# Attention heads of a hybrid block: sums with ones as weights, one product with the values for both directions, second scores in another bank

## The edit

The sums over partitions use 32 columns of ones as weights and the 128 data columns as moving operand; each of four such products fills 32 partitions of the bank. VectorE adds the part of its head, picked by a column of zeros and ones (`V_PICK`), to an accumulator, which TensorE transposes once after the last head. The scores of the second direction go to the bank of the gates (`GT[0]`) and wait for the gate's reader in place of `evacuate(0)`. The masked scores of both directions are added on VectorE and put side by side with the `far` blocks in one tile `mix`, so that each of the two value blocks is multiplied once with 256 columns (`from_tokens`); the products with the states stay one for each direction (`from_state`). `from_tokens` stands after five of the eight steps of the last projection, where `outputs(1)` stood after six.

```diff
+V_NSP, V_PSP, V_LBV, V_OML, V_PICK = 16, 18, 20, 21, 22
+NV = 23
...
+        scores = [AB, GT[0]]
...
+        state_0, near_0, far_0, far_1, near_1, state_1 = range(6)
+        mix = at(o, 6, P)
...
+            TOKENS_AT = KT - 3
...
-            def mod_sums(dst, picks, rows_):
-
-                n = picks.shape[1]
+            def mod_sums():
+
                 for m in range(4):
-                    i = mm(dst[:, n * m:n * m + n], rows_[:, P * m:P * m + P], picks, start=True, stop=True)
+                    i = mm(OB[32 * m:32 * m + 32, 0:P], ones[:, 0:32], wmod[:, 0, P * m:P * m + P], start=True, stop=True)
                 return i
...
                     if d == 0:
                         pe.wait_ge(S("orms_out"), last(h))
                     else:
-                        pe.wait_ge(S("att_out"), this(h, 0))
+                        pe.wait_ge(S("rg_out"), this(h, 1))
                     for t in range(2):
                         s = slice(P * t, P * t + P)
-                        mm(AB[:, s], e2[d][:, s], e1[d][:, s], start=True, stop=True)
+                        mm(scores[d][:, s], e2[d][:, s], e1[d][:, s], start=True, stop=True)
...
-                def outputs(d):
+                def from_state(d):
                     if d == 0:
                         pe.wait_ge(S("mod_out"), this(h))
                     pe.wait_ge(S("att_out"), this(h, d))
-                    for t in range(2):
-                        s = slice(P * t, P * t + P)
-                        mm(OB[:, s], vv[:, t, :], att[d][:, t, :], start=d == 0 and t == 0, stop=False,
-                           skip_group_check=True)
-                    key, s = (0, slice(P, T)) if d == 0 else (1, slice(0, P))
-                    mm(OB[:, s], vv[:, key, :], far[d][:, 1, :], start=False, stop=False, skip_group_check=True)
                     pe.wait_ge(S("q0_out"), this(h, d))
-                    mm(OB[:, 0:T], far[d][:, 0, :], q0[d], start=False, stop=d == 1,
+                    mm(OB[:, 0:T], mix[:, (state_0, state_1)[d], :], q0[d], start=d == 0, stop=d == 1,
                        skip_group_check=True).then_inc(S("inter_mm"), 1)
+
+                def from_tokens():
+                    pe.wait_ge(S("att_out"), this(h, 1))
+                    pe.wait_ge(S("v_out"), this(h))
+                    for t, first_block in enumerate((near_0, far_1)):
+                        mm(OB[:, 0:T], vv[:, t, :], mix[:, first_block:first_block + 2, :].rearrange("p a b -> p (a b)"),
+                           start=False, stop=False, skip_group_check=True)
...
-                mod_sums(OB, ones[:, 0:1], wmod[:, 0, :]).then_inc(S("mod_mm"), 1)
+                mod_sums().then_inc(S("mod_mm"), 1)
                 attention(1)
-                outputs(0)
+                from_state(0)
                 loaded("gb")
-                down_k(PJ[0][:, 0:T], W("gb"), h_x, end=KT - LATE)
-                outputs(1)
-                down_k(PJ[0][:, 0:T], W("gb"), h_x, first=KT - LATE).then_inc(S("gb_mm"), 1)
+                down_k(PJ[0][:, 0:T], W("gb"), h_x, end=TOKENS_AT)
+                from_tokens()
+                from_state(1)
+                down_k(PJ[0][:, 0:T], W("gb"), h_x, first=TOKENS_AT).then_inc(S("gb_mm"), 1)
...
+            pe.wait_ge(S("kdT_out"), this(HEADS - 1, 0))
+            pe.transpose(TB[:, 0:P], mod_acc, ident[:]).then_inc(S("mod_rows"), 1)
...
                 def evacuate(d):
                     dve.wait_ge(S("zero_set"), 1)
                     dve.wait_ge(S("att_mm"), this(h, d))
-                    dve.wait_ge(S("inter_mm"), last(h, d))
+                    dve.wait_ge(S("inter_mm"), last(h, 1))
                     dve.copy_predicated(att[d], causal[d][:].bitcast(u32).unsqueeze(1).to_broadcast([P, 2, P]),
-                                        AB[:, 0:256].rearrange("p (a b) -> p a b", a=2))
-                    cp(far[d].rearrange("p a b -> p (a b)"), AB[:, 256:512]).then_inc(S("att_out"), 1)
+                                        scores[d][:, 0:256].rearrange("p (a b) -> p a b", a=2))
+                    out_blocks = slice(state_0, far_0 + 1, 2) if d == 0 else slice(far_1, state_1 + 1, 2)
+                    i = cp(mix[:, out_blocks, :], scores[d][:, 256:512].rearrange("p (a b) -> p a b", a=2))
+                    if d == 1:
+                        link(i)
+                        i = tt(mix[:, near_0:near_1 + 1:near_1 - near_0, :], att[0], att[1], ALU.add)
+                    i.then_inc(S("att_out"), 1)
...
                 dve.wait_ge(S("mod_mm"), this(h))
-                tt(modB[:, bass.ds(h * 4, 4)], OB[:, 0:4], par2[:, bass.ds(h * 4 + 16, 4)], ALU.add).then_inc(S("mod_out"), 1)
+                dve.wait_ge(S("mod_out"), last(h))
+                stt(mod_acc, OB[:, 0:P], col(V_PICK), mod_acc, ALU.mult, ALU.add).then_inc(S("mod_out"), 1)
...
+            dve.wait_ge(S("mod_rows"), 1)
+            by_part = lambda v: v.rearrange("p (h m) -> p m h", m=4)
+            link(tt(by_part(modB[:]), TB[:, 0:P].rearrange("p (m r) -> p m r", m=4)[:, :, 0:HEADS], by_part(par2[:, 16:48]), ALU.add))
             link(ts(aff2, aff2, 1.0, None, ALU.add))
```

More of the change, by code:

```diff
@@ L58 @@
 V_CW, V_CB, V_BA, V_BX, V_LAM, V_LB, V_HG, V_N1, V_N2 = 0, 4, 5, 7, 9, 11, 13, 14, 15
-V_NSP, V_PSP, V_LBV, V_OML = 16, 18, 20, 21
-NV = 22
+V_NSP, V_PSP, V_LBV, V_OML, V_PICK = 16, 18, 20, 21, 22
+NV = 23
 SLOT = 4096
@@ L181, in build @@
         o += 1024
-        kdT, att, far = ([at(o + 256 * (2 * j + d), 2, P) for d in range(2)] for j in range(3))
-        o += 6 * 256
+        kdT, att = ([at(o + 256 * (2 * j + d), 2, P) for d in range(2)] for j in range(2))
+        o += 4 * 256
+        state_0, near_0, far_0, far_1, near_1, state_1 = range(6)
+        mix = at(o, 6, P)
+        o += 6 * P
         by128, by64, q0 = ([at(o + 256 * (2 * j + d), T) for d in range(2)] for j in range(3))
@@ L206, in build @@
         fin_g = at(A_MG, D)
+        mod_acc = at(A_T + 11600, P)
         modT = at(A_T + 11264, P)[0:4 * KT]
@@ L650, in attention @@
                         r = CH * (key % 4)
-                        mm(AB[r:r + CH, CH * query:CH * query + CH], e4[d][:, CH * key:CH * key + CH],
+                        mm(scores[d][r:r + CH, CH * query:CH * query + CH], e4[d][:, CH * key:CH * key + CH],
                            e3[d][:, CH * query:CH * query + CH], start=True, stop=True)
@@ L656, in attention @@
                         r = CH * (key % 4)
-                        mm(AB[r:r + 2 * CH, CH * query:CH * query + 2 * CH], by64[d][:, CH * key:CH * key + 2 * CH],
+                        mm(scores[d][r:r + 2 * CH, CH * query:CH * query + 2 * CH], by64[d][:, CH * key:CH * key + 2 * CH],
                            by64[d][:, CH * query:CH * query + 2 * CH], start=True, stop=True)
                     key, query = (0, P) if d == 0 else (P, 0)
-                    mm(AB[:, 384:512], by128[d][:, key:key + P], by128[d][:, query:query + P], start=True, stop=True)
+                    far_at, state_at = ((3, 2), (2, 3))[d]
+                    mm(scores[d][:, P * far_at:P * far_at + P], by128[d][:, key:key + P], by128[d][:, query:query + P], start=True, stop=True)
                     pe.wait_ge(S("kdT_out"), this(h, d))
@@ L663, in attention @@
                     for t in range(2):
-                        i = mm(AB[:, 256:384], kdT[d][:, t, :], vv[:, 2 + t, :], start=t == 0, stop=t == 1)
+                        i = mm(scores[d][:, P * state_at:P * state_at + P], kdT[d][:, t, :], vv[:, 2 + t, :], start=t == 0, stop=t == 1)
                     i.then_inc(S("att_mm"), 1)
-                def outputs(d):
+                def from_state(d):
                     if d == 0:
@@ L754, in turn_mod @@
             def turn_mod():
-                pe.wait_ge(S("mod_rows"), 1)
+                pe.wait_ge(S("mod_rows"), 2)
                 pe.wait_ge(S("orms_out"), this(HEADS - 1))
@@ L1127, in _ @@
                 A(s_gb[:, h, :], PJ[0][:, 0:T], ACT.Sigmoid).then_inc(S("gb_out"), 1)
-            act.wait_ge(S("mod_rows"), 2)
+            act.wait_ge(S("mod_rows"), 3)
             A(modT, bank[6][0:4 * KT, 0:P], ACT.Copy).then_inc(S("mod_rows"), 1)
-            act.wait_ge(S("mod_rows"), 3)
+            act.wait_ge(S("mod_rows"), 4)
             act.dma_start(mod_dram.rearrange("(a p) -> a p", p=P), modT).then_inc(S("mod_rows"), 16)
-            act.wait_ge(S("mod_rows"), 19)
+            act.wait_ge(S("mod_rows"), 20)
             act.dma_start(gate1, mod_dram[None, 0:D].to_broadcast([P, D])).then_inc(S("mod_in"), 16)
@@ L1265, in _ @@
             dve.memset(zeros[:], 0.0)
+            dve.memset(mod_acc, 0.0)
             link(dve.memset(eps_t[:], EPS))
             dve.wait_ge(S("ident_set"), 1)
+            dve.tensor_reduce(par[:, V_PICK, :], ident[:].rearrange("p (m r) -> p r m", m=4)[:, 0:HEADS, :], AX.X, ALU.add)
             dve.wait_ge(S("ssq_out"), 4)
@@ L1327, in _ @@
             dve.wait_ge(S("zero_set"), 1)
-            N_STEP = 20
+            N_STEP = 21
```

(2 more changed lines are left out.)

## The computation

```python
mx = jnp.split((sc @ w_mod[l] + b_mod[l])[:, None, :], 6, axis=-1)      # the last 4 of 6 parts: in the head loop
...
def step(s, inp):                                   # one chunk of 32 tokens of one head and direction
    qc, kc, vc, lcc = inp
    ltot = lcc[:, :, -1:, :]
    s_new = jnp.exp(lcc[:, :, -1, :])[..., None] * s + jnp.einsum('bhck,bhcv->bhkv', kc * jnp.exp(ltot - lcc), vc)
    lmid = lcc[:, :, CHUNK // 2:CHUNK // 2 + 1, :]
    o_inter = jnp.einsum('bhck,bhkv->bhcv', qc * jnp.exp(lcc), s)
    att = jnp.einsum('bhck,bhsk->bhcs', qc * jnp.exp(lcc - lmid), kc * jnp.exp(lmid - lcc))
    att = jnp.where(mask, att, 0.0)
    return s_new, o_inter + jnp.einsum('bhcs,bhsv->bhcv', att, vc)
...
for rev, f_x, f_c in ((False, ffx_cm, ffc), (True, fbx_cm, fbc)):       # both directions, same q and v
    o_c, s_c = hgrn2_direction(qc, f_c, vc, lb, s0, rev, need_ctx)      # context gives the first state
    o_x, _ = hgrn2_direction(qx_cm, f_x, vx_cm, lb, s_c, rev, True)
    yb_x = yb_x + o_x
yb_x = from_colmajor(head_rmsnorm(yb_x, hg_norm_g), rows)
```

## Baseline

| | before |
|---|---|
| time, median of 3 runs | 992.45 us |
| the profiled execution's own time | 993.62 us |
| its span | 991.9 us |
| PE busy | 858.9 us (87%) |
| PE weight loads (PEld), overlapping PE | 533.1 us (54%) |
| VectorE (DVE) busy | 374.7 us (38%) |
| ScalarE (ACT) busy | 315.1 us (32%) |
| GpSimd (POOL) busy | 63.9 us (6%) |
| DMA | 285.46 MB, mean 288 GB/s |

### Profiler output for the unedited kernel

How to read it: one execution, slowest core, us unless ns; L and a number is a source line. 1 busy time by engine, 2 the same in 40 slices (tenths; PEclk the granted TensorE clock), 3 DMA queues, 4 the chain that set the end, 5 groups by cost and what they waited for, 6 DMA issues and landing times.

```text
span 991.9 us, 13126 instructions
## 1 busy us (share of the span) xinstructions
PE 858.9 (87%) x4755; PEld 533.1 (54%) x4755; DVE 374.7 (38%) x901; ACT 315.1 (32%) x577; POOL 63.9 (6%) x106
## 2 busy tenths in 40 slices
PE   3999999999999999999999999496455745799786
PEld 1668686868696969698867443222121211333431
DVE  2358484848575757673124824100001000010102
ACT  5373746465554646461004120101010010101202
POOL 1011111111111102020000000000000000000000
PEclk9899999999999999999999999897786887799999
DMA  9966363544545453538994999999999999999995
GB/s 369 324 145 191 96 188 98 167 118 148 137 130 137 128 145 120 150 82 280 373 427 176 392 405 385 429 428 427 427 429 427 428 427 427 426 429 428 429 420 220
DMA packets 126803, 285.46 MB, mean 288 GB/s; under 512 B 6865, under 2 KB 101297, under 8 KB 113201
## 3 DMA queue, kind: packets, MB, share of 16 engines
q1 hardware_dynamic: 125536, 283.30, 76.2%
q10 hardware_dynamic: 1232, 1.70, 0.5%
HBM read 283.91 MB, written 1.06 MB: 287 GB/s over the span
## 4 chain that ended last, share of the span: by engine, by line
PE 64%; DMA 26%; issue 3%; SPq 2%; DVE 2%; ACT 2%; ACTq 1%; POOL 1%; DVEq 0%; POOLq 0%
PE bank L557 37%; DMA arena<-in_w 26%; PE bank L866 9%; PE bank L877 4%; PE bank L775 3%; SPq L470 2%; PE bank L853 1%; PE bank L590 1%; PE bank L887 1%; PE bank L647 1%; PE bank L664 1%; PE bank L673 1%; PE bank L628 1%; PE bank L627 1%; PE bank L678 1%
## 5 line engine op out<-in xcount | busy, mean ns | idle before, releaser
L557 PE MATMUL bank<-arena 128*128 128x256 f32 (+3 forms) x1792 | 402.6, 382 | 2.1 <-DVE arena L1323 1.5
L557 PEld LDWEIGHTS bank<-arena 128*128 128x128 f32 x1792 | 299.9, 191 | 85.8 <-issue 55.5
L866 PE MATMUL bank<-arena 128*32 128x512 f32 (+1 forms) x1024 | 156.4, 658 | 71.0 <-DMA arena<-in_w 70.8
L866 PEld LDWEIGHTS bank<-arena 128*32 128x32 f32 (+1 forms) x1024 | 44.8, 127 | 180.1 <-issue 104.2
L877 PE MATMUL bank<-arena 128*32 128x512 f32 (+1 forms) x512 | 80.4, 673 | 26.4 <-DMA arena<-in_w 25.0
L1657 DVE TENSOR_TENSOR arena<-arena,bank 128x512 f32<-128x512 f32 x10 | 10.3, 1031 | 236.1 <-PE bank L866 236.1
L1202 ACT ACTIVATE arena<-bank 128x512 f32<-128x512 f32 x10 | 6.0, 597 | 192.1 <-PE bank L866 192.1
L877 PEld LDWEIGHTS bank<-arena 128*32 128x32 f32 (+1 forms) x512 | 22.0, 129 | 77.4 <-issue 48.5
L1666 DVE TENSOR_TENSOR arena<-bank,arena 128x512 f32<-128x512 f32 x20 | 13.7, 691 | 131.1 <-PE bank L877 131.0
L1206 ACT ACTIVATE arena<-bank 128x256 f32<-128x256 f32 x10 | 3.8, 384 | 144.3 <-PE bank L930 144.3
L1366 DVE SCALAR_TENSOR_TENSOR arena<-arena 128x512 f32<-128x512 f32 x56 | 42.0, 751 | 1.7
(11 more groups left out here) (311 smaller groups left out, 884.8 us busy)
## 6 DMA issues: line engine op xcount, KB each, us to landing
arena<-in_w SPq DMA_DIRECT2D x90, 2048.0 KB, 25.7
arena<-in_w_in SPq DMA_DIRECT2D x72, 512.0 KB, 7.1
arena<-in_w_mod SPq DMA_DIRECT2D x11, 2048.0 KB, 8.0
arena<-in_w SPq DMA_DIRECT2D x8, 1024.0 KB, 14.5
arena<-in_w_proj_a SPq DMA_DIRECT2D x8, 512.0 KB, 8.7
arena<-in_w_proj_b SPq DMA_DIRECT2D x8, 512.0 KB, 7.5
arena<-in_w_out SPq DMA_DIRECT2D x2, 2048.0 KB, 10.8
arena<-in_w SPq DMA_DIRECT2D x8, 512.0 KB, 22.4
```

What stands on the lines that cost most here:

```text
L557: i = mm(dst, w(k), rhs(k), start=k == 0, stop=k == KT - 1)
L866: i = mm(acc[w * b:w * b + w, :], xg[:, k, w * b:w * b + w], wtile(kind, b, u)[:, k, :], start=k == 0, stop=k == KT - 1)
```

## A guess before measuring

TensorE was taken to set the head stage's time: 0.84 us saved a head, 6.7 us over eight, less about 0.7 us after the last head, net about 6.0 us, giving 986.4 us, range 983.8 to 990.2.

## Timing with the edit

The kernel now needs 0.63% less time.

The changed kernel takes 985.76 us (median of 4 runs, 985.17 to 985.89); the kernel before took 991.9 us in the runs beside it (4 runs, 990.16 to 992.95). The ratio is 0.9937, 95% interval 0.9924 to 0.9949: 6.1 us faster. Over the 25 runs of the kernel before that were made beside four of the experiments its median is 991.38 us, and by that figure the gain is 5.6 us.

The account below looks back on a forecast made before the run.

Parts of the forecast that it names:

- Shorter sums over partitions: In each head, the four sums with ones as weights were to take 0.45 us for 0.81, saving 0.36 us.
- One product with the values for both directions: In each head, two products 256 columns wide (0.86 us) were to replace six token products (1.34 us), saving 0.48 us.
- TensorE would not wait for the longer VectorE chain: Behind the second scores in each head, some 0.9 us of the 2.68 us slack was to remain, so no TensorE wait.
- The loss after the last head: After the last head only, VectorE's longer chain and one more transposition were to give back about 0.7 us.
- The earlier step: Token products placed one step earlier in each head were to take 0.43 us of the 2.68 us slack.

## Review

### Why the prediction was right, and what it left out

The prediction said 986.4 us, 6.0 us faster; the kernel took 985.76 us, 6.1 us faster in the runs beside it and 5.6 us against the 25 runs of the kernel before. The main cause is the one that it named: in the head loop TensorE's instruction stream sets the length of a head (it is busy throughout, at a granted clock of 1.00), and the change takes 0.83 us out of it, so that a head falls from 51.27 to 50.44 us. Eight times 0.83 less 1.11 us lost after the last head is 5.5 us. That VectorE and GpSimd kept their order was not in the reckoning, and there the forecast had luck.

- **Shorter sums over partitions.** Forecast 0.36 us a head, measured 0.34. The sums themselves fell from 0.81 to 0.35 us, where 0.45 was forecast, but 0.12 us came back in the products on either side of them, where nothing was forecast: that the two errors cancel is luck. With 128-column weights and one moving column an instruction took 0.81 / 8 = 101 ns. The Trainium skill ("TensorE: Matmul & The Clock Gate", section "LDWEIGHTS (loading the stationary operand)") puts a weight load at columns / 1.2 ns, by which I estimate 107 ns for 128 columns; the trace agrees with its 101 ns, as from a series of weight loads. With 32 columns of weights and 128 moving columns an instruction took 44 ns.
- **One product with the values for both directions.** Forecast 0.48 us a head, measured 0.49: six products of 128 columns give way to two of 256, which take 0.86 us. On a kernel that kept the old sums this part gave 3.5 us (988.15 against 991.68 us) once one VectorE addition was put ahead of the place where it met a GpSimd product; without that it gave nothing (992.05 against 991.38 us).
- **TensorE would not wait for the longer VectorE chain.** Right: the added scores are ready 1.1 us before they are read (0.9 forecast), and no idle time stands there.
- **The loss after the last head.** Forecast 0.7 us, measured 1.11: this term was undersized. It counted VectorE's longer chain and one more transposition, and these came to 0.47 and 0.17 us, since the added sum of the scores lies in front of everything that the first projection behind the loop waits for. It left out that TensorE also comes 0.47 us sooner to the end of its work after the second scores, and then waits that much longer for VectorE.
- **What the prediction left out.** It counted the slack of the second scores only up to where TensorE reads them, and gave the second bank no worth. Both missed a limit that lies elsewhere. Behind the added sum of the two scores VectorE makes an addition of one for the second direction's gate, and GpSimd makes a product at a time set by ScalarE. When the product goes first, the addition takes 0.82 to 0.86 us in place of 0.28; the square for the head norm is then late by way of ScalarE, and TensorE waits some 0.3 us in a head, and longer after the last. In the changed kernel the addition starts 0.21 us ahead of the product: the shorter sums bring VectorE's work 0.34 us forward against that product, and the second bank keeps 0.2 us of it. With the old sums put back the addition came 0.13 us behind the product and was held up in all eight heads. With one bank for both scores TensorE waited 0.20 us a head and the two started within 0.02 us of each other: in five of eight heads GpSimd was held up, which cost TensorE next to nothing, in three VectorE was, and the kernel took 989.29 us, 3.5 us more. So the sum came right because the parts hold each other up. The new sums with everything else as before gave 0.5 us (990.89 against 991.38 us, not clear of nothing), the change without the new sums gave nothing, and the whole change some 6 us. No run had the new sums and the second bank without the merged products.
- **The earlier step.** The prediction counted it as slack, not as time. With the token products put back by one step of the last projection, the kernel took 985.49 us, the same.

On the meeting of VectorE and GpSimd the Trainium skill ("SBUF — State Buffer", section "Who interferes with whom") states that the two share a pair of ports as an exclusive lock and that the one that comes second is blocked until the other has ended. The trace agrees: in the kernel with the old sums put back, an addition that starts 0.13 us behind a product of 0.80 us ends 0.15 us after it (338.59 and 338.44 us). By the same section a `tensor_scalar` can take that pair; the reciprocal, when it ran beside the product, took 1.76 us, as without it, and was not held up.

### What to carry to other kernels

When one engine's stream is full, time taken out of it counts in full, but only as long as the other engines keep their order. Ahead of such a change, follow each engine whose work moves by a few tenths of a microsecond to its next instruction, and look for what it then meets, above all VectorE and GpSimd, and not only for the wait behind the moved result. Test the parts of a change also without each other: here two parts that without each other were worth next to nothing made 6 us together, and eight waits of 0.20 us, 1.6 us by themselves, cost 3.5 us.

### What the runs showed of the hardware

- A VectorE addition of a constant over 128x258 float32 elements took 0.28 us alone and 0.82 us when a GpSimd product of the same size had started 0.13 us earlier. With starts within 0.02 us of each other, either the addition took 0.86 us and the product 0.73, or the addition 0.29 and the product 0.88 to 0.90.
- The GpSimd product took 0.80 us in place of 0.73 when it started during VectorE's addition of the two scores, 0.22 us after that addition's start (336.65 and 337.64 us).
- In one execution the granted clock fell from 1.00 to 0.50 in part of the projection behind an idle time of TensorE of 1.91 us and cost 1.8 us. With one bank for both scores the idle time at the same place was also 1.91 us, and the clock stayed at 1.00. What decides between them is open.
